# The second expert's down weights, loaded in the third tile of the second stage

**Profiler page.** The page is one execution under the profiler, slowest core; times in us unless marked ns, Lnnn a source line. Parts: engine busy times, 40 slices in busy tenths (PEclk is TensorE's granted clock), DMA queues, the critical chain, the costliest instruction groups (busy, mean ns, idle before and its releaser), DMA issues. The chain is left out here.

```text
span 733.3 us, 12005 instructions
## 1 busy us (share of the span) xinstructions
PE 706.1 (96%) x3847; PEld 555.5 (76%) x3847; DVE 563.3 (77%) x871; ACT 452.4 (62%) x708; POOL 146.3 (20%) x154
## 2 busy tenths in 40 slices
PE   7899999999999999999998999999999999999994
PEld 3677887887787778788787788888888888888841
DVE  5865766866868884453884999999999999999757
ACT  6555355354456652122332988988888888888745
POOL 1010010110110111000103243333333333331114
PEclk9999999999999999999999999999999999999998
DMA  9992830330311647204259899999999999998758
GB/s 349 268 299 73 196 86 13 73 86 0 86 59 65 233 143 298 105 29 173 87 203 361 336 347 395 384 388 387 398 391 384 386 399 380 370 411 318 279 188 329
DMA packets 79642, 178.78 MB, mean 244 GB/s; under 512 B 41184, under 2 KB 45224, under 8 KB 71416
## 3 DMA queue, kind: packets, MB, share of 16 engines
q1 hardware_dynamic: 70104, 160.80, 60.7%
q0 software_dynamic: 9216, 16.93, 6.2%
q10 hardware_dynamic: 288, 0.62, 0.3%
HBM read 159.58 MB, written 35.37 MB: 266 GB/s over the span
## 5 line engine op out<-in xcount | busy, mean ns | idle before, releaser
L2163 DVE TENSOR_TENSOR wg_lo<-wg,wg_hi 128x1024 fp32r<-128x1024 f32 x128 | 150.7, 1218 | 4.6 <-ACT wg_hi L1361 4.5
L1361 ACT ACTIVATE wg_hi<-wg 128x1024 fp32r<-128x1024 f32 x128 | 128.8, 1061 | 7.0 <-PE psZ L1225 4.3
L1225 PE MATMUL psZ<-wg_hi,xg_hi 128*128 128x512 f32 x256 | 103.5, 404 | 0.6 <-ACT xg_hi L1361 0.6
L1225 PE MATMUL psZ<-wg_hi,xg_lo 128*128 128x512 f32 x256 | 101.4, 396 | 0.0
L1225 PE MATMUL psZ<-wg_lo,xg_hi 128*128 128x512 f32 x256 | 100.8, 394 | 0.0
L832 PE MATMUL psZ<-wi_hi,xT_hi 128*128 128x512 f32 (+1 forms) x256 | 96.9, 378 | 2.5 <-DVE wi_lo L1758 2.5
L832 PE MATMUL psZ<-wi_hi,xT_lo 128*128 128x512 f32 (+1 forms) x256 | 94.0, 367 | 0.0
L832 PE MATMUL psZ<-wi_lo,xT_hi 128*128 128x512 f32 (+1 forms) x256 | 94.0, 367 | 0.0
L2317 DVE TENSOR_TENSOR wd_lo<-wd,wd_hi 128x2048 fp32r<-128x2048 f32 x31 | 71.1, 2292 | 22.3 <-ACT wd_hi L1361 22.3
L2498 POOL DMA_INDIRECT y_d<-y_t,idx_dst x32 | 49.1, 1535 | 190.6 <-ACT y_t L1361 190.6
L2494 POOL DMA_INDIRECT xg<-h_d,idx_src x32 | 56.9, 1777 | 29.8 <-issue 17.4
(11 more groups left out here) (328 smaller groups left out, 1307.0 us busy)
## 6 DMA issues: line engine op xcount, KB each, us to landing
wg<-w_gate SPq DMA_DIRECT2D x32, 1024.0 KB, 9.7
wg<-w_up SPq DMA_DIRECT2D x32, 1024.0 KB, 15.6
wd<-w_down SPq DMA_DIRECT2D x32, 1024.0 KB, 10.7
y_d<-wo_stage SPq DMA_DIRECT2D x1, 4608.0 KB
mix_d<-mix_t SPq DMA_DIRECT2D x9, 512.0 KB, 3.2
m_t<-mix_d SPq DMA_DIRECT2D x9, 512.0 KB, 3.6
h_d<-h_t SPq DMA_DIRECT2D x9, 512.0 KB, 3.6
wi_raw<-w_in SPq DMA_DIRECT2D x4, 1024.0 KB, 14.6
```

The lines of the kernel that those rows point to most:

```text
L1225: last = nc.tensor.matmul(psZ[z][:], a[:, c, :], w, start=(n == 0), stop=(n == 3 * DC - 1))
L1361: return nc.scalar.activation(out, in_, ACT.Copy)
L2163: tt(wg_lo[k][:, :, c, :], wg[k][:, :, c, :], wg_hi[p][:].bitcast(F32), ALU.subtract).then_inc(s_wgl, 1)
```

**Old kernel.**

- median of 3 runs: 734.82 us (733.11 to 735.05)
- the profiled execution: 735.02 us, its span 733.3 us
- TensorE (PE) busy: 706.1 us, 96%
- VectorE (DVE) busy: 563.3 us, 77%
- ScalarE (ACT) busy: 452.4 us, 62%
- GpSimd (POOL) busy: 146.3 us, 20%
- memory traffic: 266 GB/s over the span

**Computes.**

```python
xp = xp + jnp.concatenate([att, gm], axis=-1) @ w_out[l]
xp = xp + hier_moe(rmsnorm(xp, norm_ffn_g[l]), *moe_args)
...
# in hier_moe: route each row to 2 of 32 experts, then
for e in range(N_EXPERTS):
    hid = jax.nn.silu(t @ w_gate[e]) * (t @ w_up[e])
    y = y + combine[:, e:e + 1] * (hid @ w_down[e])
```

**Change tried.** The transfer of the second expert's down weights (wd[1], 1 MB) is issued in the third tile of the second stage, behind the three transfers of the first expert, after a wait for the sample tile's u activation (s_u). Behind the second stage only the gate and up weights of that expert are loaded. The number of transfers and their sizes stay as they were.

```diff
@@ sync engine, stage2(t), t == 2 @@
                     sp.wait_ge(s_vn, T)
                     sp.dma_start(g_sample, vn_t[0:N_SAMPLE, :]).then_inc(s_kvout, 16)
                     load_expert(0)
+                    sp.wait_ge(s_u, T)
+                    load_down(0, 1, 1, s_wd[1])
                 elif t == 6:
                     sp.dma_start(rows(mix_d, T_P), mix_t[:]).then_inc(s_mix, 16)
@@ after the second stage @@
             sp.wait_ge(s_op, 2 * T)
-            load_expert(1)
+            load_gate_up(0, 1, 1, s_wg[1])
             store_h(T_P)
             load_gate_up(0, 2, 2, s_wg[2])
```

**Estimate beforehand.** TensorE was taken to work without a break except at the hand-over, where the last h_t store and then the first gather hold the chain. 734.8 - 2.0 (traffic) - 0.5 (clock) = 732.3 us, range 729.9 to 734.8.

**After the run.** New time over old: 0.9971, so close to no change.

| | before | changed |
|---|---|---|
| median of 22 runs each, side by side | 735.38 us | 732.64 us |
| ratio of the changed kernel to before | | 0.9971, 95% interval 0.9961 to 0.9981 |
| profiled execution, its span | 735.02 us, 733.3 us | 732.05 us, 730.3 us |

The kernel is faster by 0.29%, about 2.1 us by the ratio. One of the 22 runs of the kernel before took 1100.79 us, about half as long again as any other, and is not in the ratio.

The account below looks back on a forecast made before the run.

Parts of the forecast that it names:

- 2.0 from the traffic: Hand-over from second stage to experts: gather issued about 0.6 us earlier and shortened from 4.69 to about 3.3 us, together 2.0 us.
- 0.5 from the clock: After the hand-over: shorter TensorE idle time may keep the clock up; a third of at most 1.45 us counted, 0.5 us.
- about 0.6 us of earlier issue: Hand-over: the store lands earlier, but the gather also needs idx_src, written at 386.72 us, so its issue gains about 0.6 us.
- This term, 1.4 us in the sum: First gather: transfers queued after the store drain about 3 us earlier, so the gather takes about 3.3 us instead of 4.69.
- a third of at most 1.45 us: Clock after the hand-over: five microseconds at 0.71 lose at most 1.45 us, of which 0.5 us is counted as gain.
- The reason given: Hand-over: TensorE's idle time, 3.00 us before the change, gets shorter, which may keep the clock up; 0.5 us counted.
- delays the load of a tile's mixed rows (m_t) there by about 3 us: Second stage: the m_t reader starts about 3 us later, but its tile's products begin only near 303.10 us, so nothing is lost.

**Why the prediction was right.**

**The cause.** The kernel became faster because the first gather of expert rows no longer meets queued weights on the DMA engines. With the change it took 3.67 us instead of 4.69, and was issued 0.51 us earlier after the last store of h; together TensorE got its rows 1.54 us earlier. Holding back the third expert's gate and up weights until the gather had landed, with nothing taken from ahead of the store, gave a gather of 3.65 us and a ratio of 0.9978; the change has 0.9971, with intervals that overlap. The rest of the gain, some 0.6 us of the timed 2.1, fits the clock, but that share is worked out, not shown: in this pair of profiles the clock gave 1.62 us, while closing TensorE's idle time in the kernel before with more filler products (products whose output nobody reads) gained 0.7 and 0.4 us in two timings whose intervals both reach to no gain.

**The time.** Forecast were 2.5 us of gain, 2.0 from the traffic and 0.5 from the clock. Measured were 2.1 us, with 1.54 us of traffic in the profiles. With more fillers in both kernels, which take the half clock out of the hand-over in both profiles, the profiles differ by 1.36 us and the medians by 1.1 us.

**The store is not the gate that pays.** The prediction saw that the indices of the gather come up right behind the store and leave only about 0.6 us of earlier issue; it was 0.51 us. How little that step is worth by itself it did not see. With the megabyte (the second expert's down weights) moved just behind the store, the store landed in 5.9 us and the gather was issued as early as with the change, yet the gather took 5.50 us and the kernel gained nothing (ratio 1.0006, 0.9992 to 1.0020). The packet records of the traces show why. The last packet of SyncE's queue ended 12.67 us after the issue of the store in the kernel before, 12.88 us with the megabyte just behind the store, and 10.21 us with the change. In all four kernels profiled with weights still moving beside the gather, the gather landed only 1.0 to 1.1 us after that packet. An earlier issue behind the same queue gained nothing, as the landing followed the end of the queue.

**The gather.** It was put at 3.3 us; it took 3.67 us with the change, and between 3.58 and 3.65 us in three other kernels in which almost nothing was queued beside it. The engines stood at 0.11 of their time from 388 to 390 us, just behind its issue, so less traffic could hardly shorten it further. This term, 1.4 us in the sum, measured 1.0 us. The Trainium skill, in "DMA: Bandwidth & Descriptors", section "Queues, rings and completion order", says that each DMA engine takes turns, packet by packet, between the queues that have work for it. The traces agree in part: in the kernel before, packets of the gather's queue and of SyncE's moved side by side from 390.73 to 392.06 us. But the first of the gather's came 2.35 us after its issue (1.81 with the change), and it landed 1.0 us after the last of SyncE's, so its turns did not take it past the queued weights; what held it is not shown. In the section "Anatomy of one DMA — SWDGE (gpsimd) path" of the same page a DMA issued by GpSimd has a fixed cost of about 2.0 us. That fits a gather that takes 3.6 us on nearly idle engines, its first packet 1.8 us after its issue; no run here varies its size, so the fixed part itself is not measured.

**The clock.** The prediction counted a third of at most 1.45 us, from five microseconds at a mean of 0.71. The bound was too low, because that stretch cut off the start of the low clock: in the kernel before it stood at 0.61 from 394 to 396 us and at 0.53 from 396 to 398 us, and its price was 1.62 us in the chain of waits. The reason given, that a shorter idle time keeps the clock up, did not hold in the changed kernel, though TensorE there did not idle while the gather was under way (its fillers, at half clock, filled the wait). From 380 to 400 us the mean granted clock is 0.91 in both profiles, and over whole timed runs, the tail included, it averages 0.994 in 22 of the changed kernel and in 52 of the kernel before. The low clock fell elsewhere: at 0.50, the lower of TensorE's two levels, from 388 to 390 us, under fillers that ran while the rows were still on their way. So that the 0.5 us counted for the clock lie near the 0.6 us left over is luck. With TensorE's gaps filled, the clock stayed at 1.00 through the hand-over in all three such profiles, and it did so too with the megabyte loaded behind the gather, where TensorE idled 1.38 us instead of 3.00. The Trainium skill, in "TensorE: Matmul & The Clock Gate", Part 1, says that the clock is halved or full by how busy TensorE has been recently; the 3.00 us of idle time ahead of the low stretch in the kernel before, and its absence where more fillers ran, agree. But in the changed kernel the low clock came after idle times of 0.54 and 1.52 us, which the kernel before passed at full clock; why it falls at one place or the other is not shown.

**The second stage.** That the megabyte delays the load of a tile's mixed rows (m_t) there by about 3 us and costs nothing was right: less the shift common to all, the reader started 3.0 us later, and the next load was issued at its old place. The early place is not needed either: with the same weights loaded only behind the gather the ratio was 0.9977.

**What to carry to other kernels.**

Where a small indirect load is what the next stage waits for, look at what is queued on the DMA engines while it runs, not only at what stands ahead of the store that it depends on: here the same megabyte was worth 0.3% when it was out of the way of the gather, and nothing when it stood just behind the store. When two gates end within a microsecond of each other (store landed at 387.5 us, indices written at 386.9 us), opening the later one gives no more than their distance; look for the gain in the step behind both. And where fillers keep TensorE's clock, ask what the low clock would fall on: here, under fillers that ran while data was on its way, it cost about 0.1 us.

**What the runs showed that was not expected.**

The time of every kernel here spreads over 2 us and more, and one source is the last microseconds. The kernel before with more fillers had one profile, of two, whose stretch from the issue of the last h_t store to the last y_t copy was 1.67 us shorter than that of the kernel before, yet its span was 733.5 us against 733.3. From the start of that copy to the end it took 733.5 - 699.51 = 34.0 us, the kernel before 733.3 - 701.13 = 32.2 us. In the slower tail the last sums on TensorE took 2.55 and 3.05 us for four products each, in the other 1.98 and 1.88 us, with a granted clock of 0.66 from 720 to 725 us against 1.00. So one profile of each kernel, with 3.0 us between the spans, would have overstated a change that is worth 2.1 us.
